# A three-job encoder layer on eight cores: the barrier between jobs taken out, and each block's logarithms moved behind an exponential

## The diff under test

Seven things move. The barrier is gone on all engines, and single waits stand in its place. The PSUM banks of c1 and of the convolution are numbered on by two, and three output-stage buffers lie elsewhere. The first job's second to fourth weight loads wait for its normalised tiles 6, 9 and 11. In c1 a pair's transposes and evictions come one unit later. In attention some value loads are issued at other steps. The weight loads of later head pairs wait for one more mark. And the two logarithms of a block (the helper `log_sums`) stand behind the exponential of their step.

```diff
-        xt2s = [area(6144 + 1024 * i, 1024) for i in range(4)]
-        ots = [area(10240 + 1024 * i, 1024) for i in range(2)]
-        junk2s = [area(12288 + 512 * i, 1024, BF16) for i in range(2)]
+        xt2s = [area((6144, 7168, 11424, 8192)[i], 1024) for i in range(4)]
+        ots = [area(9376 + 1024 * i, 1024) for i in range(2)]
+        junk2s = [area((5632, 21056)[i], 1024, BF16) for i in range(2)]
...
+        def c1_bank(un, part):
+            return PB[(3 * (un % 2) + part + 2) % 6]
+        def conv_bank(s):
+            return PB[(s + 2) % 4]
...
-            def stage_end(k):
-                e.drain().then_inc(sem["stage"], 1)
-                e.wait_ge(sem["stage"], 5 * k)
...
# SyncE
-                stage_end(k)
+                e.wait_ge(sem["dve_rope"], m.at("dve_rope", ("tab", job)))
                 for i in range(2):
                     load_x(job, rest[i], n0 + i)
...
-                    if 0 < hp < 4 and n == 0:
-                        load_far_mid(job, hp, 1)
...
+                    if 0 < hp < 4 and n == 4:
+                        load_far_mid(job, hp, 1)
-                    if hp < 3 and n == 9:
+                    if hp < 3 and n == 6:
                         load_near_last(job, hp + 1)
-                    if hp < 3 and n == 16:
+                    if hp < 3 and n == 11:
                         load_far_mid(job, hp + 1, 0)
-                    if hp < 3 and n == 20:
+                    if hp < 3 and n == 22:
                         load_near_first(job, hp + 1)
...
# GpSimd
-            for w in range(4):
+            load_w(0, 0)
+            for w in range(1, 4):
+                e.wait_ge(sem["dve_norm"], m.at("dve_norm", ("hb", 0, (6, 9, 11)[w - 1])))
                 load_w(0, w)
...
-                if job > 0:
-                    for i in range(2):
-                        e.wait_ge(sem["st_y%d" % i], m.at("st_y%d" % i, (job - 1, NTE - 2 + i)))
-                k += 1
-                stage_end(k)
...
# TensorE
-                stage_end(k)
...
+                    if un == 0:
+                        e.wait_ge(sem["dve_hT"], m.at("dve_hT", (job, len(first_tiles(job)) - 1)))
+                    if job > 0 and un < 2:
+                        e.wait_ge(sem["dve_out"], m.at("dve_out", ("scaled", job - 1, NTE - 2 + un)))
...
-                    n = pair_at(job, un, 1)
+                    n = pair_at(job, un, 2)
...
# ScalarE
                 for N in range(4 * NSTEP):
-                    if N >= 8 and (N - 8) % 6 == 0:
-                        log_sums(job, (N - 8) // 6)
                     if N >= 9 and (N - 9) % 6 == 0:
                         inverse(job, (N - 9) // 6)
                     e.wait_ge(sem["pe_score"], m.at("pe_score", (job, N)))
...
                     m.put("act_exp", (job, N))
+                    if N >= 8 and (N - 8) % 6 == 0:
+                        log_sums(job, (N - 8) // 6)
```

More of the change, by code:

```diff
@@ L301, in emit @@
             "ld_f0", "ld_f1", "ld_f2", "ld_r0", "ld_r1", "ld_r2", "ld_r3", "st_y0", "st_y1",
-            "pool_set", "stage",
+            "pool_set",
             "act_norm", "dve_norm", "pe_xpose", "dve_hT", "act_sin", "dve_rope",
@@ L479, in sync_program @@
             m.put("ld_c", "prm", 16)
-            k = 0
             load_gain(0)
@@ L487, in sync_program @@
                 if job > 0:
-                    e.wait_ge(sem["ld_val"], m.at("ld_val", job - 1))
+                    e.wait_ge(sem["pool_ones"], m.at("pool_ones", (job - 1, len(v_tiles(job - 1)) - 1)))
                 e.dma_start(out=val[:], in_=vald[job]).then_inc(sem["ld_val"], 16)
                 m.put("ld_val", job, 16)
-                k += 1
-                stage_end(k)
                 n0, rest = len(first_tiles(job)), a_order(job)[1]
+                e.wait_ge(sem["dve_rope"], m.at("dve_rope", ("tab", job)))
                 for i in range(2):
@@ L633, in pool_program @@
                 e.wait_ge(sem["pe_proj"], m.at("pe_proj", ("kq", job, 0, len(kq_chunks(job)) - 1)))
+                e.wait_ge(sem["pe_pv"], m.at("pe_pv", (job, 0, 5, 1)))
                 load_w(job, 8)
@@ L636, in pool_program @@
                     e.wait_ge(sem["pe_proj"], m.at("pe_proj", ("kq", job, hp + 1, len(kq_chunks(job)) - 1)))
+                    e.wait_ge(sem["pe_pv"], m.at("pe_pv", (job, hp + 1, 5, 1)))
                     load_w(job, 9 + hp)
@@ L697, in conv @@
                     e.wait_ge(sem["dve_c2"], m.at("dve_c2", ("co", job, s - 4)))
-                if s in (0, 3):
+                if s in (0, 2):
                     e.wait_ge(sem["dve_c1"], m.at("dve_c1", (job, 18 if s == 0 else 19)))
@@ L704, in conv @@
                 for k in range(9):
-                    ins = e.matmul(PB[s % 4], lhsT=band[s][:, k, :], rhs=u4[:, s, k:k + QL], start=(k == 0), stop=(k == 8))
+                    ins = e.matmul(conv_bank(s), lhsT=band[s][:, k, :], rhs=u4[:, s, k:k + QL], start=(k == 0), stop=(k == 8))
                 ins.then_inc(sem["pe_conv"], 1)
@@ L743, in project_values @@
                 for kc in range(8):
-                    ins = e.matmul(PB[n % 4], lhsT=hT[:, kc, r, 128 * b:128 * b + 128], rhs=wblk[0][:, kc, :],
+                    ins = e.matmul(conv_bank(n), lhsT=hT[:, kc, r, 128 * b:128 * b + 128], rhs=wblk[0][:, kc, :],
                                    start=(kc == 0), stop=(kc == 7), skip_group_check=True)
@@ L929, in tensor_program @@
                 for un, g, i in c1_units():
-                    bs = 3 * (un % 2)
+                    if un == 0:
+                        e.wait_ge(sem["dve_hT"], m.at("dve_hT", (job, len(first_tiles(job)) - 1)))
+                    if job > 0 and un < 2:
+                        e.wait_ge(sem["dve_out"], m.at("dve_out", ("scaled", job - 1, NTE - 2 + un)))
                     wa, wb, wc = [c1_weights(g, part) for part in range(3)]
@@ L936, in tensor_program @@
                         e.wait_ge(sem["dve_c1"], m.at("dve_c1", (job, un - 2)))
+                    if g == 0 and i in (2, 3):
+                        e.wait_ge(sem["dve_hT"], m.at("dve_hT", (job, len(first_tiles(job)) + 4 * i - 5)))
                     if i < 4:
@@ L939, in cols @@
                             return hT[:, kc, i, Q0:Q0 + QL]
-                        project(PB[bs], wa, 0, cols)
-                        project(PB[bs + 1], wb, 0, cols).then_inc(sem["pe_c1"], 1)
+                        project(c1_bank(un, 0), wa, 0, cols)
+                        project(c1_bank(un, 1), wb, 0, cols).then_inc(sem["pe_c1"], 1)
                         m.put("pe_c1", ("ab", job, un))
-                        project(PB[bs + 2], wc, 0, cols).then_inc(sem["pe_c1"], 1)
+                        project(c1_bank(un, 2), wc, 0, cols).then_inc(sem["pe_c1"], 1)
                         m.put("pe_c1", ("g", job, un))
@@ L947, in cols @@
                             return halo(hT[:, kc])
-                        a, b = [PB[bs + j][:, 0:32].rearrange("p (r s n) -> p r s n", r=4, s=2) for j in range(2)]
+                        a, b = [c1_bank(un, j)[:, 0:32].rearrange("p (r s n) -> p r s n", r=4, s=2) for j in range(2)]
                         project(a, wa, 0, cols)
@@ L1074, in evict_values @@
                 dst = Vs[n % 3].rearrange("p k (x c) -> p k x c", x=3)[:, :, 0:3:2, :]
-                e.activation(out=dst, in_=PB[n % 4].rearrange("p (k x c) -> p k x c", k=4, x=2), func=AF.Copy).then_inc(sem["act_v"], 1)
+                e.activation(out=dst, in_=conv_bank(n).rearrange("p (k x c) -> p k x c", k=4, x=2), func=AF.Copy).then_inc(sem["act_v"], 1)
                 m.put("act_v", (job, n))
@@ L1112, in scalar_program @@
                     rope_sines(0)
-            k = 0
             for job in range(NJOB):
-                k += 1
-                stage_end(k)
                 for un, g, i in c1_units():
-                    bs = 3 * (un % 2)
+                    if job > 0 and un == 0:
+                        e.wait_ge(sem["dve_out"], m.at("dve_out", ("ot", job - 1, NTE - 2)))
                     e.wait_ge(sem["pe_c1"], m.at("pe_c1", ("ab", job, un)))
@@ L1122, in scalar_program @@
                     n = 512 if i < 4 else 32
-                    e.activation(out=sigts[un % 2][:, 0:n], in_=PB[bs + 1][:, 0:n], func=AF.Sigmoid).then_inc(sem["act_c1"], 1)
+                    e.activation(out=sigts[un % 2][:, 0:n], in_=c1_bank(un, 1)[:, 0:n], func=AF.Sigmoid).then_inc(sem["act_c1"], 1)
                     m.put("act_c1", ("ab", job, un))
@@ L1126, in scalar_program @@
                         e.wait_ge(sem["pe_c1"], m.at("pe_c1", ("g", job, un)))
-                        e.activation(out=sigts2[un % 2], in_=PB[bs + 2], func=AF.Sigmoid).then_inc(sem["act_c1"], 1)
+                        e.activation(out=sigts2[un % 2], in_=c1_bank(un, 2), func=AF.Sigmoid).then_inc(sem["act_c1"], 1)
                         m.put("act_c1", ("g", job, un))
@@ L1138, in scalar_program @@
                         e.wait_ge(sem["pe_stat"], m.at("pe_stat", (job, s - 2)))
```

(24 more changed lines are left out.)

## The computation

```
h = rms_norm(x, norm_pre);  z = h @ w_in            # D = 1024 -> 3584
q, k, v, g_attn, c_a, c_b, g_conv = split(z)
q, k = rope_partial(q), rope_partial(k)
# (window, dilation) = (128,1), (512,4), (2048,16), joined by their softmax denominators
attn = dilated_mixture_attention(q, k, v) * silu(g_attn)
u = depthwise_conv31(c_a * sigmoid(c_b)) + conv_b
conv = (silu(layer_norm(u)) @ w_pw + b_pw) * silu(g_conv)
y = concat([attn, conv]) @ w_out
out = x + rms_norm(y, norm_post)
```

## Baseline

| what | before |
|---|---|
| time, median of 3 runs | 1800.09 us (1795.46 to 1800.84) |
| profiled execution | 1792.65 us, span 1791.1 us |
| TensorE matmul busy | 1471.4 us, 82% of the span |
| VectorE, ScalarE busy | 987.6 us, 905.5 us |
| granted clock of the cores | 0.916 to 0.929 |
| TensorE waits at L670 for the barrier (POOLq L565) | 49.4 us in 2 |
| TensorE waits at L782 for DMA, at L818 for VectorE L1263 | 24.6 us in 3, 19.2 us in 6 |
| chain that ended last, by engine | PE 53%, DVE 15%, DMA 11% |

### Profiler output for the unedited kernel

The page is one execution under the profiler, slowest core; times in us unless marked ns, Lnnn a source line. Parts: engine busy times, 40 slices in busy tenths (PEclk is TensorE's granted clock), DMA queues, the critical chain, the costliest instruction groups (busy, mean ns, idle before and its releaser), DMA issues.

```text
span 1791.1 us, 33454 instructions; the slowest of 8 cores (1757.2 to 1791.1 us)
## 1 busy us (share of the span) xinstructions
PE 1471.4 (82%) x12048; PEld 766.5 (43%) x12048; DVE 987.6 (55%) x1333; ACT 905.5 (51%) x1438; POOL 104.8 (6%) x149
## 2 busy tenths in 40 slices
PE   1678999888878756998988987884789999898898
PEld 0334434355555323443435556432334344454553
DVE  3666342366677836634237667683664520576766
ACT  3453452376586425255236658552554523466664
POOL 1000131000000000013000000000000310000000
PEclk9989999898969978999989986897899999899989
DMA  9331724343576762173524466767325225255537
GB/s 206 99 98 31 141 76 110 58 95 85 114 210 208 227 127 84 36 136 80 124 41 109 89 134 195 219 219 135 99 77 107 63 71 122 41 116 113 127 119 271
DMA packets 213088, 215.37 MB, mean 120 GB/s; under 512 B 100288, under 2 KB 186304, under 8 KB 212160
## 3 DMA queue, kind: packets, MB, share of 16 engines
q1 hardware_dynamic: 174144, 173.61, 33.5%
q0 software_dynamic: 37488, 34.91, 13.7%
q10 hardware_dynamic: 1296, 4.72, 0.9%
HBM read 188.22 MB, written 44.04 MB: 130 GB/s over the span
## 4 chain that ended last, share of the span: by engine, by line
PE 53%; DVE 15%; DMA 11%; ACT 7%; issue 7%; SPq 4%; POOL 1%; POOLq 1%; DVEq 0%; ACTq 0%
PE psall L670 28%; PE psall L705 5%; PE psall L744 4%; DMA y<-s_AR 4%; DMA s_AR<-s_AR 4%; SPq L450 3%; PE psall L729 2%; PE psall L690 2%; DVE s_AR L1447 2%; DVE s_AR L1218 2%; PE psall L664 2%; DMA s_AR<-xw 2%; ACT s_AR L1037 2%; POOL s_AR L621 1%; PE psall L885 1%
## 5 line engine op out<-in xcount | busy, mean ns | idle before, releaser
L670 PE MATMUL psall<-s_hT,s_wblk 128*128 128x512 bf16 (+1 forms) x2320 | 529.2, 378 | 10.1 <-DVE s_CH L1352 10.1
L1182 ACT ACTIVATE s_AR<-psall 128x1024 bf16<-128x1024 f32 (+1 forms) x288 | 272.5, 952 | 157.0 <-PE psall L818 83.1
L670 PEld LDWEIGHTS psall<-s_hT,s_wblk 128*128 128x128 bf16 x2320 | 207.8, 100 | 251.4 <-issue 35.6
L1410 DVE TENSOR_TENSOR s_AR<-s_AR,s_cb 128x1024 bf16<-128x1024 bf16 (+1 forms) x288 | 182.2, 644 | 89.4 <-ACT s_AR L1182 87.5
L664 PE MATMUL psall<-s_cb,s_AR 128*128 128x128 bf16 x640 | 63.7, 261 | 125.3 <-DVE s_AR L1218 113.4
L744 PE MATMUL psall<-s_wblk,s_hT 128*128 128x512 bf16 x640 | 152.8, 388 | 0.0
L1218 DVE SCALAR_TENSOR_TENSOR s_AR<-s_AR,s_small 128x1024 bf16<-128x1024 f32 x80 | 100.9, 1283 | 80.6 <-ACT s_small L1029 40.7
L670 PE MATMUL psall<-s_hT,s_AR 128*128 128x512 bf16 (+1 forms) x432 | 98.0, 387 | 50.7 <-POOLq L565 49.4
L1295 DVE CAST s_AR<-psall 128x512 bf16<-128x512 f32 x48 | 33.2, 691 | 149.1 <-PE psall L670 148.2
L664 PEld LDWEIGHTS psall<-s_cb,s_AR 128*128 128x128 bf16 x640 | 50.4, 117 | 141.4 <-issue 139.9
L690 PE MATMUL psall<-s_wblk,s_catA 128*128 128x512 bf16 x384 | 101.1, 387 | 10.1 <-DVE s_AR L1447 10.1
(11 more groups left out here) (113 smaller groups left out, 2209.2 us busy)
## 6 DMA issues: line engine op xcount, KB each, us to landing
s_AR<-xw SPq DMA_DIRECT2D x119, 512.0 KB, 4.7
y<-s_AR SPq DMA_DIRECT2D x48, 512.0 KB, 3.9
s_AR<-vscr SPq DMA_DIRECT2D x60, 384.0 KB, 5.5
vscr<-s_AR SPq DMA_DIRECT2D x96, 192.0 KB, 2.2
s_AR<-vscr SPq DMA_DIRECT2D x24, 480.0 KB, 7.0
s_AR<-s_AR SPq DMA_DIRECT2D x192, 32.5 KB, 2.2
s_catA<-wpw POOLq DMA_DIRECT2D x12, 512.0 KB, 11.3
s_wblk<-wkq POOLq DMA_DIRECT2D x12, 512.0 KB, 6.9
```

What stands on the lines that cost most here:

```text
L670: ins = e.matmul(ps, lhsT=w[:, kc, c0:c0 + 128], rhs=cols(kc), start=(kc == 0), stop=(kc == 7))
L1182: e.activation(out=P[N % 3][:, 0:2 * w].rearrange("p (h n) -> p h n", h=2), in_=PSALL[:, b0:b0 + 1024].rearrange("p (h n) -> p h n", h=2)[ ...
L1410: e.tensor_tensor(out=pt, in0=pt, in1=mask.unsqueeze(1).to_broadcast([128, n, w]), op=ALU.mult).then_inc(sem["dve_mask"], 1)
```

## Expected

The prediction said three places count: the two seams, the start and the attention block ends. It summed 1800 - 42 (seams) - 12 (start) - 8 (value loads) + 34 (logarithms) = 1772 us, range 1735 to 1812 us.

## Timing with the edit

New time over old: 0.9685, so faster.

| what | before | after |
|---|---|---|
| time, median of the runs taken together | 1797.78 us | 1741.26 us (1735.08 to 1743.02) |
| ratio, 95% interval | | 0.9685 (0.9645 to 0.9725) |
| slowest core in the profiled execution | 1791.1 us (core 3) | 1741.4 us (core 0) |
| granted clock of the cores | 0.916 to 0.929 | 0.931 to 0.943 |

What follows compares the result with a forecast made beforehand.

Steps and rivals of the forecast that it cites:

- The seams: At two seams between jobs, TensorE would wait only for output tile 14's scaling, not the barrier: 21 us each, 42 off.
- The logarithms: At 45 attention block ends, logarithms behind the exponential end 1.1 us later; 0.75 us a block kept, 34 us added.
- The start: In the first 66 us, weights share bandwidth with awaited tiles; later weights let twelve tiles through: 12 us off.
- The value loads: At a head pair's start, value loads at new steps free small transfers TensorE waits for: 8 us off.
- The strongest way to the other side: Logarithms cost 70 us, late weights halve the seam gain, the start brings nothing: near 1840 us; chance of slower 0.16.

## Looking back

### Why the prediction was right in its direction and wrong in its size

The kernel became 56.5 us faster (ratio 0.9685, interval 0.9645 to 0.9725). The forecast was 28 us, half of that. The main cause of the gain is two things that the change took out, worth 42.0 and 40.8 us in the mean core: the barrier at the two seams between jobs, and the waits of TensorE at the transposes inside the projection stage c1, with the lower granted clock beside them. The moved logarithms took about 50 us of it back; with them alone put back ahead of the exponential the kernel took 1689.6 us. Stage by stage this makes 41.4 us in the mean core of the traces; the slowest core gained 49.7 us there, and how the medians come to 56.5 us is not shown.

That the measured 1741 us lies inside the stated range of 1735 to 1812 us is in part luck. In the mean core a gain of 40.8 us that the forecast did not have was partly offset by two errors the other way: the start missed its forecast by 13.0 us (1.0 us longer in place of 12 shorter), and attention by 15.0 us (41.0 us longer, where 34 less 8 were forecast).

- **The seams, 42 us: right.** The forecast was that TensorE, in place of the barrier, waits only for the scaling of output tile 14. The time between the last output matmul and the first projection went from 47.0 to 5.0 us over both seams. With the barrier alone put back the kernel took 1789.1 us, some 45 us more. About 8 us of that are at the start, by a meeting of the barrier with the first job's later weight loads, and c1 was 4 us shorter behind each seam, so a seam is worth some 18 us net. Of the 24.4 us of the first seam on core 3, GpSimd's drain alone was 10.4.
- **c1, left out: the step that failed most.** The forecast had no term for the transposes one unit later. c1 became 40.8 us shorter, 11 to 15 in every job. TensorE had waited for rows whose squares, table load, logarithm, exponential and scaling came just behind the unit before: in the first job's c1 on core 3 six waits and 15.5 us, two of them 5.98 us long, at a granted clock of 0.91. Now it projects another unit meanwhile, and the clock is 0.97. With the transposes alone put back the kernel took 1799.5 us, c1 was 53 us longer in all on cores 0 to 3, and the clock in the first one was 0.91 again. The page of the kernel before had shown it: 113.4 us of TensorE's idle time stood beside the transposes, 53.2 of them in the first 70 us and 50.1 in the three c1 stages, and the forecast did not use that row. The Trainium skill, in "ScalarE: Activation LUTs", section "What ACT_TABLE_LOAD costs", gives about 1283 ns for a table load and about 1380 ns more for a drain at every switch. The trace agrees on the first, with 1.28 us inside each of the two long waits, and not on the second: only 0.07 us pass between the instruction before the load at 95.89 us and the load, and 0.02 us between the load and the next.
- **The logarithms, 34 us added: right in kind, sized too small.** The mechanism was that the exponential of 1.02 us comes between the end of a block and the logarithms that the next block's accumulation waits for, 1.1 us at 45 block ends. The forecast then took off a third, since later steps would absorb it. In sum they absorbed nothing: attention was 49.8 us longer than with the logarithms ahead, 1.1 us for each of the 45, and TensorE waited for every one (93.5 us in 45 waits, where the other order has 38.6 us for logarithms and numerators together). In the traced block end TensorE did nothing else meanwhile: the next scores, whose banks had been free since 404.5 us, started at 408.36 us, behind the weighted values of 407.80 us. The Trainium skill, in "PSUM — Partial Sum Buffer", section "Engine vs sequencer instructions", says that matmuls start and complete in program order; the trace agrees, with 1.59 us of idle time at this place and the next scores only behind it.
- **The start, 12 us taken off: wrong.** The step was that the DMA engines were busy for 0.82 of the first 66 us, so that fewer weights would let the tiles through. The first projection came 1.0 us later. Between 34 and 46 us VectorE and ScalarE work through the rotary tables and sines, for a DMA share of 0.22 as for one of 1.13; and the second weight load was released only at 48.1 us (core 3), so it met the last tiles. Without the waits of the weight loads the kernel's ratio was 0.9726 (0.9693 to 0.9759) against 0.9685, and its first projection came 0.8 us earlier in the mean core: 12 us are not there in either direction.
- **The value loads, 8 us taken off: wrong cause.** The step was that the loads' new steps save 8 us of the 24.6 and 19.2 us of waits at a head pair's start. With their old steps alone the kernel's ratio was 0.9668 against 0.9685, and with the logarithms ahead 0.9392 against 0.9385. The 24.6 us stayed at 24.6 or 24.7 us in every run. The near-key waits of 19.2 us are no longer in the trace, with the loads at either place, and attention with the logarithms ahead is 9 us shorter than before the change (577.4 against 586.2 us). What did that stays open: the later weight loads of the head pairs were not tried alone, and the granted clock is 0.88 in the first job's attention where it was 0.85.
- **The strongest way to the other side** (nothing absorbs the 1.1 us, and the clock falls with the new gaps, 70 us) came true in its first half only: attention cost 50 us, and its clock did not fall. In the first job's attention it is 0.88 with the logarithms behind the exponential and with them ahead of it, and 0.85 before the change. That the start would bring nothing was right; that late weights would halve the gain at the seams was not.

### What to carry to other kernels

When two engines read the same accumulators at the end of a block, whatever the in-order matmul queue waits for goes first on its engine, ahead of work that is wanted only a step later: a 1.02 us instruction put ahead of it cost 1.1 us at each of 45 block ends. A wait that the page gives by line should be split by stage before it is explained, since 113 us at one helper's line were 53 at the start and 50 in the three c1 stages, and c1 became 41 us shorter by a shift of one unit. A high DMA share says that the engines are busy, not that anyone waits for them: with the share down from 1.13 to 0.22 over 16 us the engines did nearly the same work.

### What the runs showed that was not expected

- Parts of one change meet each other. The waits at the transposes are longer without the barrier (22.0 against 15.5 us in job 1's c1 on core 3), and with the barrier the later first weight loads made the start 8 us longer. By the times, the barrier (45 us) and the transposes (55) less the logarithms (54) make 46 us of net gain where 56.5 were measured; by the traces of cores 0 to 3 they make 55 us, where both traces show 41. So whether the parts add up is not settled.
- The granted clock went with TensorE's idle time in c1: 0.91 with six waits of 15.5 us in all, 0.97 without them, 0.91 again when they were put back. With the waits gone TensorE's busy time in the first job's c1 fell by 3.9 us and its idle time by 10.2 us.
- GpSimd's drain in the barrier took 5.0 to 10.4 us at a seam, behind the landing of the last output store, so taking out the drain is part of what removing the barrier gained.
